# Clamp, reciprocal and factor in one operation less, and fourteen weight subtractions a layer moved from VectorE to GpSimd

### What is the reference?

```python
def _masked_softmax(logits, mask):
    s = jnp.where(mask, logits, NEG_INF)
    m = jnp.max(s, axis=-1, keepdims=True)
    e = jnp.where(mask, jnp.exp(s - m), 0.0)
    return e / jnp.maximum(jnp.sum(e, axis=-1, keepdims=True), TINY)

for layer in range(DEPTH):
    h = _rmsnorm(x, norm_attn[layer])
    proj = h @ w_in[layer]
    ...
    # o_sb: stick-breaking attention, o_mb: moba attention with a top-k of blocks
    # nsa: g = sigmoid(gates); g[0] * o_cmp + g[1] * o_slc + g[2] * o_win
    # diff: p = _masked_softmax(sc, dist >= 0); w = p[:, :, 0] - lam * p[:, :, 1]; w @ v
    x = x + mixed @ w_out[layer]
    h2 = _rmsnorm(x, norm_mlp[layer])
    x = x + jnp.square(jax.nn.relu(h2 @ w_up[layer])) @ w_down[layer]
```

### What does the change do?

`weigh`: for nsa and diff units one operation clamps the sums and multiplies them by the inverse of the gate or of the factor, and the reciprocal of that is the factor with which the weights are scaled. The product behind the reciprocal goes, with its drain. `over_gates` (1 + exp(-x), the inverse of the sigmoid) was there before in place; now it is kept. `lam_over` costs one more reciprocal of 2 columns a layer.

`low_part`: `wL` of the pieces n = A_AT["k2"] = 22 to 35 is subtracted by GpSimd, 14 a layer. GpSimd gets a walk over the steps, in which the selection mask of a unit (`select`) stands as early as it can, and the subtraction one step after the piece ends in TensorE's program (VectorE had it two steps after). As `split_done` is a counter, GpSimd waits once for VectorE's last piece before its own first one, and VectorE waits once for GpSimd's last, in front of `add_group(NC)`.

```diff
+LOW_BY_POOL = range(A_AT["k2"], R_ATT * SLOTS + OUT_A)
+SEL_STEP = {u: max([v + 1 for v in range(u) if UNITS[v].part == 0], default=0) - 1
+            for u, x in enumerate(UNITS) if x.kind == "nsa" and x.part == 0}
...
-                dve.tensor_scalar(gates, gates, 1.0, None, ALU.add)
+                dve.tensor_scalar(over_gates, gates, 1.0, None, ALU.add)
                 dve.drain()
-                dve.reciprocal(gates, gates)
+                dve.reciprocal(gates, over_gates)
...
-                    dve.tensor_scalar(denom[:, col], denom[:, col], TINY, None, ALU.max)
+                    first = (1 + x.part) * HEADS + x.pair * 2
+                    if x.kind == "moba":
+                        dve.tensor_scalar(denom[:, col], denom[:, col], TINY, None, ALU.max)
+                    else:
+                        dve.scalar_tensor_tensor(denom[:, col], denom[:, col], TINY,
+                                                 lam_over if x.kind == "diff" else over_gates[:, x.t, first:first + 2],
+                                                 ALU.max, ALU.mult)
                     dve.drain()
                     dve.reciprocal(recip[:, col], denom[:, col])
                     dve.drain()
-                    if x.kind == "nsa":
-                        first = (1 + x.part) * HEADS + x.pair * 2
-                        dve.tensor_tensor(recip[:, col], recip[:, col], gates[:, x.t, first:first + 2], ALU.mult)
-                        dve.drain()
                     if x.kind == "diff":
-                        dve.tensor_tensor(recip[:, col], recip[:, col], lam_pair, ALU.mult)
-                        dve.drain()
...
                     dve.tensor_tensor(lam_one, lam_one, lam_scale, ALU.mult)
+                    dve.drain()
+                    dve.reciprocal(lam_over, lam_pair)
...
-                    for name in STREAM:
-                        if i == PIECE_STEP[name] + 2:
-                            split_for(A_AT[name])
...
-                        if i == step + 2 and closes_piece(y):
-                            split_for(R_ATT * SLOTS + y // NC)
...
-                    if step + 2 >= N_STEPS and closes_piece(y):
-                        split_for(R_ATT * SLOTS + y // NC)
+                dve.wait_ge(split_done, layer * (ROUNDS1 * SLOTS) + (SLOTS + LOW_BY_POOL.stop))
                 for d in range(NC):
                     add_group(NC + d)
...
+                def low_part(n):
+
+                    slot = n % SLOTS
+                    pool.wait_ge(high_done, layer * ((R_ATT + R_OUT) * SLOTS) + (n + 1))
+                    if n == LOW_BY_POOL.start:
+                        pool.wait_ge(split_done, done + (SLOTS + n))
+                    pool.tensor_tensor(wL[:, slot, :], wraw[:, slot, :], wH[:, slot, :].bitcast(F32), ALU.subtract
+                                       ).then_inc(split_done, 1)
+
+                settle(pool, (sel_done, layer + 1))
+                for i in range(-1, N_STEPS):
+                    for u, step in SEL_STEP.items():
+                        if i == step:
+                            select(u)
+                    for name in STREAM:
+                        if i == PIECE_STEP[name] + 1:
+                            low_part(A_AT[name])
+                    for y, step in enumerate(OUT_STEP):
+                        if i == min(step + 1, N_STEPS - 1) and closes_piece(y):
+                            low_part(R_ATT * SLOTS + y // NC)
```

More of the change, by code:

```diff
@@ L422, in emit @@
         gates = bit(NT * 12).rearrange("p (t g) -> p t g", t=NT)
+        over_gates = bit(NT * 12).rearrange("p (t g) -> p t g", t=NT)
+        lam_over = bit(2)
         kc_diag = bit(2 * CMP_PAD)
@@ L2516, in _, with select @@
                 at = layer * MAPS1
[L2517 to L2520, removed]
+                done = layer * (ROUNDS1 * SLOTS)
+                def select(u):
+                    x = UNITS[u]
                     width = tiles_of(x)
-                    before = max([v for v in range(u) if UNITS[v].part == 0], default=None)
+                    before = max([v for v in SEL_STEP if v < u], default=None)
                     for hh in range(2):
```

### Where does the old version spend its time?

How to read it: one execution, slowest core, us unless ns; L and a number is a source line. 1 busy time by engine, 2 the same in 40 slices (tenths; PEclk the granted TensorE clock), 3 DMA queues, 4 the chain that set the end, 5 groups by cost and what they waited for, 6 DMA issues and landing times.

```text
span 3225.5 us, 41774 instructions
## 1 busy us (share of the span) xinstructions
PE 3165.7 (98%) x14512; PEld 2523.7 (78%) x14512; DVE 2026.3 (63%) x3158; ACT 773.8 (24%) x1508; POOL 289.7 (9%) x226
## 2 busy tenths in 40 slices
PE   8999999999999999999999999999999999999998
PEld 7766888887668888888887788888888877788887
DVE  6687655676776555654457865445645477764546
ACT  5575100035751000100014430001200034320003
POOL 2100000021001000200012410000000014300001
PEclk9999999999989999999999999999999999999999
DMA  7211322232112222222222222222222222222222
GB/s 254 75 59 59 101 98 97 92 136 93 53 56 98 98 98 94 90 98 98 94 95 92 73 80 96 98 98 88 96 92 99 92 91 90 73 91 98 91 97 72
DMA packets 86879, 301.97 MB, mean 94 GB/s; under 512 B 9387, under 2 KB 10155, under 8 KB 86488
## 3 DMA queue, kind: packets, MB, share of 16 engines
q1 hardware_dynamic: 81300, 287.68, 26.3%
q10 hardware_dynamic: 5444, 12.52, 1.2%
HBM read 298.03 MB, written 6.06 MB: 94 GB/s over the span
## 4 chain that ended last, share of the span: by engine, by line
PE 90%; DVE 4%; issue 2%; ACT 2%; DVEq 2%; DMA 0%; ACTq 0%; POOL 0%; SPq 0%; POOLq 0%
PE acc L625 20%; PE acc L627 20%; PE acc L626 20%; PE acc L1087 2%; PE acc L789 2%; PE acc L1089 2%; PE acc L1088 2%; PE acc L729 2%; PE acc L730 2%; PE acc L728 2%; PE acc L790 2%; PE acc L791 2%; PE outp L1018 1%; PE score L980 1%; PE trans L992 1%
## 5 line engine op out<-in xcount | busy, mean ns | idle before, releaser
L1778 DVE TENSOR_TENSOR wL<-wraw,wH 128x1024 fp32r<-128x1024 f32 x412 | 529.9, 1286 | 31.3 <-issue 0.6
L625 PE MATMUL acc<-opH,wH 128*128 128x512 f32 x1280 | 497.9, 389 | 0.0
L626 PE MATMUL acc<-opL,wH 128*128 128x512 f32 x1280 | 497.9, 389 | 0.0
L627 PE MATMUL acc<-opH,wL 128*128 128x512 f32 x1280 | 497.9, 389 | 0.0
L625 PE MATMUL acc<-hidH,wH 128*128 128x512 f32 x1072 | 417.0, 389 | 0.0
L626 PE MATMUL acc<-hidL,wH 128*128 128x512 f32 x1072 | 417.0, 389 | 0.0
L627 PE MATMUL acc<-hidH,wL 128*128 128x512 f32 x1072 | 417.0, 389 | 0.0
L1773 DVE CAST wH<-wraw 128x1024 fp32r<-128x1024 f32 x412 | 293.9, 713 | 133.9 <-PE acc L627 115.6
L1649 ACT ACTIVATE big<-acc 128x512 f32<-128x512 f32 x84 | 50.4, 601 | 1162.2 <-PE acc L627 1156.0
L626 PEld LDWEIGHTS acc<-opL,wH 128*128 128x128 f32 x1280 | 240.3, 188 | 50.0
L625 PEld LDWEIGHTS acc<-opH,wH 128*128 128x128 f32 x1280 | 240.3, 188 | 49.9
(11 more groups left out here) (379 smaller groups left out, 5055.2 us busy)
## 6 DMA issues: line engine op xcount, KB each, us to landing
wraw<-in_weights SPq DMA_DIRECT2D x507, 512.0 KB, 3.2
wraw<-in_weights SPq DMA_DIRECT2D x32, 384.0 KB, 2.9
big<-bias_scratch ACTq DMA_DIRECT2D x10, 512.0 KB, 3.6
big<-in_par ACTq DMA_DIRECT2D x2, 1536.0 KB, 6.4
bias_scratch<-bias_rows SPq DMA_DIRECT2D x8, 320.0 KB, 7.8
big<-in_x SPq DMA_DIRECT2D x4, 512.0 KB, 7.9
mixT<-bias_scratch ACTq DMA_DIRECT2D x2, 1024.0 KB, 5.1
out_x<-big SPq DMA_DIRECT2D x8, 256.0 KB, 2.2
```

The source lines that it names most:

```text
L625: pe.matmul(accum[:, :], wH[:, slot, w], hi[:, k, :], start=k == 0, stop=False)
L626: pe.matmul(accum[:, :], wH[:, slot, w], lo[:, k, :], start=False, stop=False)
L627: mm = pe.matmul(accum[:, :], wL[:, slot, w], hi[:, k, :], start=False, stop=k == n - 1)
L1778: dve.tensor_tensor(wL[:, slot, :], wraw[:, slot, :], wH[:, slot, :].bitcast(F32), ALU.subtract).then_inc(split_done, 1)
```

### What were the times without the change?

| | |
|---|---|
| median of 3 runs | 3227.64 us (3226.57 to 3228.21) |
| the profiled execution | 3227.28 us, span of its profile 3225.5 us |
| mean granted TensorE clock | 0.995 of full speed |
| PE busy | 3165.7 us |
| DVE busy | 2026.3 us |
| ACT busy | 773.8 us |
| POOL busy | 289.7 us |
| wL in the attention of block one (L1922, DVE) | 80 instructions, 102.5 us |

### Did it help?

New time over old: 1.0036, so close to no change.

| | before | after |
|---|---|---|
| median, 6 runs each | 3227.28 us (3226.14 to 3228.21) | 3239.01 us (3237.27 to 3240.93) |
| ratio to before | | 1.0036, interval 1.0026 to 1.0047 |
| span of the profile | 3225.5 us | 3236.0 us |

What follows compares the result with a forecast made beforehand. TensorE, busy 98%, was taken as the bound, its idle time from 184 to 270 us following VectorE. Terms summed to +2.7 us a layer, +5.4 for two, giving 3233.0 us, range 3222 to 3246.

Steps and rivals of the forecast that it cites:

- k4: Subtraction for k4's slot racing VectorE's last stick unit sum: +2.4 us if GpSimd is first, else 0; taken as +1.2.
- The length L: Time of one moved subtraction on GpSimd, during which VectorE is held off except for PSUM work: 2.4 us.
- Rivals 2 (1.9) and 3 (3.5): GpSimd's subtraction is short, near 1.9 us: 3226.5 us, chance 0.12; or long, 3.5 us: 3249 us, chance 0.20.
- Rival 1: The locks cost little and VectorE keeps its saving: 8.0 us a layer, so 3211.6 us; chance 0.15.
- v4: Subtraction for v4's slot gets in between two VectorE scans and delays the second: +1.7 us a layer.
- q4: Subtraction for q4's slot delays a sum ScalarE wants only later; VectorE then waits for TensorE anyway: 0.
- v5, q5, k5: Subtractions for these slots, in the differential units, delay L2107 or a clamp: +0.7, +0.6 and +0.5 us a layer.
- first output piece: Subtraction for the output matrix's first piece mostly under PSUM reductions, the clamp waiting 0.5 us: -0.9 us a layer.
- the ten other units: Differential units not counted in the slot terms, each saving 0.24 us of VectorE by the removed product: -2.4 us a layer.
- The selection and window units: Sixteen units before 184 us save as much VectorE work as the differential ones, but TensorE hardly idles there: 0.
- The third output piece: Its subtraction makes L2114 wait, VectorE 2.1 us late, with TensorE's transposes close behind: +1.3 us a layer.
- The other pieces and the new wait: Remaining moved subtractions meet VectorE's gaps or busy TensorE; VectorE's wait for the fourteenth has 0.3 us to spare: 0.

Runs made afterwards that it cites:

- c_k4_late: The change, but GpSimd's subtraction for k4's slot also waits until VectorE has made the last stick unit's sum; 3232.50 us, 1.0012 of before.
- change_again: The changed kernel run once more without an edit; 3239.62 us, 1.0035 of the kernel before.
- the fold alone: `a_fold`: the change's merged clamp and factor kept, all subtractions back on VectorE; 3222.28 us, 0.9981 of the kernel before.
- e_where: The change, but VectorE keeps subtractions for v4, q4, k4, v5, q5, k5 and first and third output pieces; 3219.31 us, 0.9977 of before.
- f_halves: The change, with eight GpSimd subtractions halved and released at VectorE's unit ends, and the third output piece's delayed until the last normalisation; 3218.16 us, 0.9972 of before.
- k_both: `f_halves`, but subtractions for v4, q4 and k4 run whole, at the moments of their second halves; 3215.31 us, 0.9965 of before.
- i_q4_early: `f_halves`, but both halves of q4's subtraction run at the first half's moment; 3222.99 us, 0.9986 of before.
- h_diff_moved: The change, but VectorE keeps the subtractions for v4, q4, k4 and the third output piece; 3224.37 us, 0.9991 of before.
- g_sticks_own: The change, but VectorE keeps the three subtractions for v4, q4 and k4; 3228.13 us, 0.9999 of before.
- f_again: The kernel of `f_halves` run once more without an edit; 3219.65 us, 0.9974 of the kernel before.
- b_move: The change with only the fourteen subtractions a layer on GpSimd; clamp, reciprocal and product as before; 3248.08 us, 1.0063 of before.

### Why was the prediction right, and where it was not?

The forecast was 3233.0 us in a range of 3222 to 3246, with "within 0.2%" (0.44) a little above "slower" (0.40). It came out at 3239.0, slower, so in the class that I had put second, and at the upper edge of the forecast's own range (3228 to 3239). The mechanism was right, and so were most terms. One term, k4's, was mis-sized to the sum's cost; the two halves of another were off and cancelled in part, which is luck.

- **The length L** was taken as 2.4 us. GpSimd's free subtractions take 2.35 to 2.42, and the median of the 28 is 2.38. Rivals 2 (1.9) and 3 (3.5) are out. The estimate of 2.25 us from the Trainium skill, "GPSIMD Engine Reference", section "Elementwise — side-by-side cycle accounting", was 0.13 us low.
- **Rival 1**, that locks cost little, is out by the move alone: +19.5 us.
- **v4** +1.7: measured +1.35 on v4 to q4. **q4** 0: +0.09 in the first layer of the change, +0.63 in the second, and +1.8 in the first layers of `c_k4_late` and `change_again`, which lost it. It is a race as k4's is.
- **k4** +1.2, half of a race worth 0 or 2.4: this is the step that failed. The race was lost in the first layer by 0.07 us, and the price was 3.72, since TensorE's clock was also down behind it (last section). Two layers of that are some 5 us more than the sum had; `c_k4_late` gave 7.1 back. To take half of a race gave a number that neither outcome could have.
- **v5, q5, k5** at +0.7, +0.6, +0.5 and the **first output piece** at -0.9, with -2.4 for the ten other units: together -1.5. Measured from v5's copy to the third output piece's: 69.87 against 70.70, -0.83. The three locks fell on L2114 (2.36 us), L2114 (2.15) and the clamp (2.12), at the expected place or one or two instructions beside it. The term has two halves that cancelled in part. The fold gave 1.43 us in this stretch, not 3.8, and the moved subtractions cost 0.60 over the fold alone, not 2.3. Of these sizes only the first is clearly too large, because the clock differs between the traces: `e_where` has the fold's VectorE program here and a clock of 1.00 all the way (68.10 us in both layers), and against it the two are 2.60 and 1.77.
- **The selection and window units**, counted at nothing since TensorE "hardly idles" there: the fold gave 0.99 us from q2's copy to v4's in the first layer and 0.60 in the second. They were nearly hidden, not wholly.
- **The third output piece** +1.3: measured +1.50 in the first layer and +1.53 in the second. The wait that was to show it is there, in TensorE's timeline of the change:

```profile
301.17 1.06 PE L999 MATMUL trans<-const,big 128*128 128x128 f32 x8 [1.31 <-DVE big L2121]
```

- **The other pieces and the new wait**, 0: right. `e_where` has six of them on GpSimd and lost nothing. VectorE waited 2.13 us for the fourteenth subtraction (behind a stretch that started 5 us later), and the stretch behind it took 6.62 us, as against 6.55.

- **"A microsecond of VectorE is worth nearly one"** leaned on waits that name VectorE. The largest entry of TensorE's waits in that stretch, 2.7 us in two, names no engine, and ScalarE's copies stand behind 1.4 more.

Sum in the first layer: predicted +2.7, measured +4.96. k4's term alone was 2.5 short.

The Trainium skill, "SBUF — State Buffer", section "SBUF: two separate sides", stood against this change: it has an instruction of VectorE with two SBUF inputs, or in a mode that uses both ports, fully blocked for the rest of a GpSimd instruction that got the lock first. The traces agree for the sum of 3.39 us and the clamp of 2.12, and with the single-input TENSOR_SCALAR of 2.36 us taken as one of the second kind; reductions that read scores from PSUM kept their 0.55 us. By the same rule the price hangs on what is met, and that is what `f_halves` and `k_both` turned into a gain.

### What carries over to other kernels?

Before work goes from VectorE to GpSimd, read VectorE's timeline at the moment at which GpSimd will be released. If the next instruction has both inputs in SBUF, or is a TENSOR_SCALAR from SBUF to SBUF, the move costs up to GpSimd's length less what it relieves; if VectorE reads PSUM or waits for another engine for as long as GpSimd works, it cost nothing here. The release can be chosen: a wait on the counter with which VectorE ends a piece of work, and an instruction cut to the length of the gap, made 0.36% slower into 0.35% faster here, of which 0.19% is the fold's. And where two engines reach a lock within 0.2 us of each other, price both outcomes apart, with what the longer stall does behind; half of both is no forecast.

### What did the runs show that I had not expected?

A stall of TensorE costs more than its length once its clock goes down behind it. Windows of 4 us around the k4 stall, in the change:

```profile
215.00:219.00 4.00, 0.85 (x5) 0.41 (x5) 3.10 (x6) 1.39 (x4) 1.44 (x1) 1.00 0.30 113
219.00:223.00 4.00, 3.21 (x19) 2.17 (x18) 1.81 (x9) 2.14 (x8) 0.00 (x0) 0.72 0.49 149
223.00:227.00 4.00, 4.00 (x23) 2.12 (x22) 0.74 (x4) 0.96 (x3) 0.00 (x0) 0.86 0.00 1
```

and in the kernel with the fold alone, where TensorE waited 0.87 us at this place:

```profile
213.00:217.00 4.00, 2.57 (x15) 1.76 (x13) 2.93 (x10) 2.78 (x7) 0.00 (x0) 1.00 0.00 0
217.00:221.00 4.00, 3.77 (x22) 2.02 (x24) 2.33 (x9) 1.71 (x6) 0.00 (x0) 1.00 0.80 243
```

Behind the wait of 3.15 us the granted clock was 1.2 GHz for part of 8 us (0.72 and 0.86 on average), which is up to 1.7 us of TensorE's time. VectorE lost 2.16 us, and 2.2 + 1.7 is about the 3.72 of the table. In `i_q4_early` VectorE lost 1.83 us, the clock was at 0.56 and 0.59 in the next two windows, and the stretch took 4.55 us more than free.

But the clock also falls without a lock. The second layer of the kernel before, from k4's copy to v5's:

```profile
863.15:875.45 12.30, 10.64 (x53) 6.67 (x54) 7.37 (x23) 5.74 (x16) 0.00 (x0) 0.86 0.27 85
```

TensorE waited 0.87 us for the last stick unit there, as in the fold's first layer, where the stretch took 10.74 at 1.00. Both layers of all fourteen traces make this table (time and mean granted clock from k4's copy to v5's):

| what VectorE met in the last stick unit | layers | us | clock |
|---|---|---|---|
| nothing | 12 | 10.74 | 1.00 |
| nothing (the second layers of before and `h_diff_moved`, the first of `g_sticks_own` and `h_diff_moved`) | 4 | 12.23 to 12.30 | 0.86 |
| a delay of 0.9 us on L2092 (`f_halves`, `f_again`: first layers, second layers) | 4 | 11.64; 13.10 to 13.20 | 1.00; 0.87 |
| a delay of 1.8 us or more (change, `change_again`, `b_move`, `i_q4_early`) | 8 | 14.07 to 15.58 | 0.78 to 0.88 |

The clock was down in all eight layers with the long stall and in four of sixteen with none, where it cost 1.5 us. So the long stall makes it likely, and what else decides it is open. It differs between executions, as between the fold and `e_where`, and makes differences of 2 or 3 us between kernels unsafe.

The lock also changes hands instruction by instruction: two GpSimd halves issued back to back took turns with VectorE's instructions (3.53 us for 2 x 1.27, above), so a queue of short ones isn't one long stay.
